# Attention on one core: the full exponential goes to SBUF in place of PSUM, with three buffers of lower parts

## The diff under test

ScalarE writes the full exponential to a new SBUF tile, `p_full`, of which there is one. So ScalarE waits, ahead of writing it in step g, until the subtraction of step g-1 has read it. VectorE subtracts from `p_full`. The scores of step g wait for ScalarE's second exponential of step g-2 in place of the subtraction. `p_lo` has three buffers in place of four, and the subtraction of step g waits for the value products of step g-3 in place of g-4.

```diff
-        p_hi, p_lo = ([wide(latents[2 + a][:, D * b:D * (b + 1)]) for b in range(2)]
-                      + [wide(big[:, 2 * T + a * D:2 * T + (a + 1) * D]), sb(f"p_{n}3", [P, 2, 512], F32R)[:]]
-                      for a, n in enumerate(("hi", "lo")))
+        p_hi, p_lo = ([wide(latents[2 + a][:, D * b:D * (b + 1)]) for b in range(2)]
+                      + [wide(big[:, 2 * T + a * D:2 * T + (a + 1) * D])] for a in range(2))
+        p_hi.append(sb("p_hi3", [P, 2, 512], F32R)[:])
+        p_full = sb("p_full", [P, 2, 512])
...
-                        wait_from_one(pe, s["lo_made"], g - 1)
+                        wait_from_one(pe, s["raw_made"], g - 1)
...
-                        pe.matmul(ps[0:MV + 1, 7, :], vals[b][:, key_tile(j) + z, MV:2 * MV + 1], p_lo[g % 4][:, z, :],
+                        pe.matmul(ps[0:MV + 1, 7, :], vals[b][:, key_tile(j) + z, MV:2 * MV + 1], p_lo[g % 3][:, z, :],
...
-                    a.activation(src, src, ACT.Exp, scale=MSCALE).then_inc(s["raw_made"], 1)
+                    wait_from_one(a, s["lo_made"], g)
+                    a.activation(p_full[:], src, ACT.Exp, scale=MSCALE).then_inc(s["raw_made"], 1)
...
-                    wait_from_one(v, s["mixed"], g - 3)
-                    v.tensor_tensor(p_lo[g % 4], ps[:, 2 * (g % 2):2 * (g % 2) + 2, :], p_hi[g % 4].bitcast(F32),
+                    wait_from_one(v, s["mixed"], g - 2)
+                    v.tensor_tensor(p_lo[g % 3], p_full[:], p_hi[g % 4].bitcast(F32),
                                     ALU.subtract).then_inc(s["lo_made"], 1)
```

## The program it belongs to

```python
s = (jnp.einsum('bqhd,bkhd->bhqk', qn, k_nope)
     + jnp.einsum('bqhd,bkd->bhqk', qr, k_rope)).astype(jnp.float32) * scale
p = jax.nn.softmax(s, axis=-1).astype(v.dtype)
return jnp.einsum('bhqk,bkhd->bqhd', p, v)
```

## Baseline

| | |
|---|---|
| time, median of 2 runs | 3472.88 us (3472.21 to 3473.54) |
| the profiled execution's own time | 3470.6 us |
| its span | 3468.8 us |
| PE busy | 3330.2 us (96%) |
| DVE busy | 2281.6 us (66%) |
| ACT busy | 1630.0 us (47%) |
| POOL busy | 954.8 us (28%) |
| attention, first to last subtraction | from 837 to 1650 us of the span |

### Profiler output for the unedited kernel

How to read it: one execution, slowest core, us unless ns; L and a number is a source line. 1 busy time by engine, 2 the same in 40 slices (tenths; PEclk the granted TensorE clock), 3 DMA queues, 4 the chain that set the end, 5 groups by cost and what they waited for, 6 DMA issues and landing times. The chain is left out here.

```text
span 3468.8 us, 52282 instructions
## 1 busy us (share of the span) xinstructions
PE 3330.2 (96%) x19180; PEld 2875.2 (83%) x19180; DVE 2281.6 (66%) x3951; ACT 1630.0 (47%) x2114; POOL 954.8 (28%) x534
## 2 busy tenths in 40 slices
PE   8999989997999999999899599999999999999997
PEld 7888878885777777777788489999999999999996
DVE  5444457766888888887788855555555555555578
ACT  2111134444777777787444323333333333333477
POOL 2000000004888888888122100011111111111112
PEclk9999999998999999999999799999999999999998
DMA  5223447767223332220344245555555555555676
GB/s 180 99 104 115 142 169 244 262 242 209 40 66 72 68 66 54 41 45 15 126 163 151 104 143 170 176 175 175 168 163 171 175 167 164 172 175 175 210 257 224
DMA packets 350293, 506.17 MB, mean 146 GB/s; under 512 B 108384, under 2 KB 244448, under 8 KB 344912
## 3 DMA queue, kind: packets, MB, share of 16 engines
q1 hardware_dynamic: 336784, 457.39, 40.8%
q0 software_dynamic: 13088, 47.06, 5.8%
q10 hardware_dynamic: 288, 0.00, 0.0%
HBM read 366.03 MB, written 138.36 MB: 145 GB/s over the span
## 5 line engine op out<-in xcount | busy, mean ns | idle before, releaser
L64 PE MATMUL psum<-xeT_hi,w_hi 128*128 128x320 f32 x2048 | 634.7, 310 | 0.0
L66 PE MATMUL psum<-xeT_hi,w_lo 128*128 128x320 f32 x2048 | 633.1, 309 | 0.0
L65 PE MATMUL psum<-xeT_lo,w_hi 128*128 128x320 f32 x2048 | 633.0, 309 | 0.0
L2717 DVE TENSOR_TENSOR w_lo<-shared,w_hi 128x2048 fp32r<-128x2048 f32 x190 | 427.6, 2284 | 32.3 <-ACT w_hi L2552 32.2
L2552 ACT ACTIVATE w_hi<-shared 128x2048 fp32r<-128x2048 f32 x192 | 358.2, 1907 | 186.9 <-PE psum L66 186.9
L64 PEld LDWEIGHTS psum<-xeT_hi,w_hi 128*128 128x128 f32 x2048 | 384.4, 188 | 0.9
L65 PEld LDWEIGHTS psum<-xeT_lo,w_hi 128*128 128x128 f32 x2048 | 384.5, 188 | 0.6
L66 PEld LDWEIGHTS psum<-xeT_hi,w_lo 128*128 128x128 f32 x2048 | 384.5, 188 | 0.0
L2364 POOL DMA_INDIRECT xe<-x,idx_next x48 | 76.8, 1599 | 927.2 <-DVE gate_next L2749 860.7
L1573 DVE TENSOR_REDUCE mx<-psum 128x1 f32<-128x1024 f32 x256 | 311.3, 1219 | 23.9 <-PE psum L1372 20.6
L2781 DVE TENSOR_TENSOR h<-gated,psum 128x320 f32<-128x320 f32 x128 | 62.2, 486 | 330.9 <-PE psum L66 296.6
(11 more groups left out here) (445 smaller groups left out, 7848.6 us busy)
## 6 DMA issues: line engine op xcount, KB each, us to landing
shared<-in_w_gate SPq DMA_DIRECT2D x64, 1024.0 KB, 5.1
shared<-in_w_up SPq DMA_DIRECT2D x64, 1024.0 KB, 9.4
shared<-in_w_down SPq DMA_DIRECT2D x64, 1024.0 KB, 5.1
xT<-xaT SPq DMA_DIRECT2D x20, 1024.0 KB, 6.4
rec<-rec SPq DMA_DIRECT2D x20, 768.0 KB, 3.6
shared<-rec SPq DMA_DIRECT2D x20, 768.0 KB, 5.2
shared<-in_x SPq DMA_DIRECT2D x20, 512.0 KB, 5.4
cq_hi<-xT SPq DMA_DIRECT2D x20, 512.0 KB, 6.2
```

The source lines that it names most:

```text
L64: pe.matmul(out, a[0], b[0], start=first, stop=False)
L65: pe.matmul(out, a[0], b[1], start=False, stop=False)
L66: return pe.matmul(out, a[1], b[0], start=False, stop=last)
L2717: v.tensor_tensor(w_lo[n % 4][:], raw[n % 4], w_hi[n % 4][:].bitcast(F32), ALU.subtract).then_inc(s["lo_made"], 1)
```

## Forecast, written ahead of the run

TensorE was taken to set the pace before; with the change, GpSimd's 691 us and 272 subtractions of 1.2 us (326 us) stand in line, 1017 us for 815: +202 us, 3675 us, range 3605 to 3735.

## Timing with the edit

The edit cost 7.0% of the run time.

The kernel after takes 3717.24 us (median of 2 runs, 3716.91 to 3717.57), the kernel before 3472.88 us. The ratio is 1.0704, with a 95% interval of 1.0686 to 1.0721: slower by 7%. The profiled execution of after took 3716.91 us, its span is 3715.1 us.

What follows compares the result with a forecast made beforehand.

Steps and rivals of the forecast that it cites:

- What bounds before: Attention stage: TensorE sets the pace, busy 198.81 of 200 us, so refilling score banks one subtraction earlier gives little.
- the forecast's alternative without a collision: GpSimd proceeds unhindered beside the subtraction, short VectorE waits hide behind TensorE: 3465 us; a time within 2% got 0.10.
- No saving in the instruction: VectorE's subtraction keeps its size: 1.22 us from PSUM, an estimated 1.2 us with two SBUF inputs.
- The single buffer is bearable: ScalarE's second exponential waits for the preceding subtraction: 1.0 + 1.2 us in a period of 3.0, bearable.
- The collision, read from a stretched multiply: VectorE's subtraction with two SBUF inputs and GpSimd's additions exclude each other, as a 0.42 us multiply taking 1.14 us suggested.
- The sum: Attention stage: GpSimd's 691 us and 272 subtractions of 1.2 us in line, 1017 us in place of 815; 3675 us total.
- Handing over costs something, overlap at block ends gives something back: Between GpSimd and VectorE taking turns in attention: a cost and a gain, neither given a size, leaving +202 us.

## Review

### Why the kernel got slower, and where the prediction stood

**The main cause.** The subtraction now reads both inputs from SBUF, and GpSimd's additions read SBUF as well; the two exclude each other for the length of an instruction. Shown by: changing only the subtraction's first input to an SBUF tile in the kernel before gave 3719.04 us against 3472.16; adding the new wait of ScalarE and taking one of the four lower-part buffers away, with the full exponential still in PSUM, gave 3472.55 us; and with memsets in place of GpSimd's additions, as long but reading nothing, the changed kernel took 3470.64 us. In the trace of the changed kernel 200 of 272 subtractions are stretched, and each ends 1.08 or 1.09 us after the GpSimd instruction during which it began.

**What bounds before: right.** The prediction said that TensorE sets the pace and that releasing score banks earlier gives little. TensorE was busy 198.81 of 200 us in the stage, and nothing could be gained there. The earlier release of the score banks brought nothing that could be measured: the changed kernel with memsets on GpSimd has it and is at 1.0001 of before. That also measures the forecast's alternative without a collision, put at 3465 us: 3470.64 us.

**No saving in the instruction: right.** The subtraction was estimated at 1.2 us from SBUF; undisturbed it takes 1207 ns, against 1.22 us from PSUM.

**The single buffer is bearable: right.** The prediction put ScalarE's chain (wait for the preceding subtraction, then write) at 2.2 us in a period of 3.0. With the wait and three lower parts alone, the exponential still in PSUM, ScalarE waited 4.8 us for subtractions in the whole run. In the changed kernel it waits 267.7 us, but writing the full exponential to four buffers instead of one took 3708.77 us against 3717.24, a difference that the intervals leave open.

**The collision, read from a stretched multiply: right.** The prediction read it from a VectorE multiply of two SBUF inputs, about 0.42 us by its size, that took 1.14 us next to a GpSimd addition, and from the mean of 659 ns over its 40 like. The subtractions met the same rule, as the 200 stretched ones show. It works both ways: 76 of GpSimd's 512-column instructions went from 1.16 us (median) to 2.14 us.

**The sum: right within its range, by two terms that were off against each other.** The prediction put GpSimd's 691 us and 272 subtractions of 1.2 us in one line, 1017 us in place of 815, and 3675 us in all; the time is 42 us above that. (Its "about 3.6 us per step" should be 3.7 by its own sum, 1017 / 272; the total does not use it.) I merged the intervals of the changed kernel's GpSimd additions (and its other two-operand instructions) and of VectorE's subtractions as the timeline lists them. Between 839 and 1894 us at least one of them was under way for 967 us and none for 89 us. The same merging of the kernel before gives 742 and 72 us. So the loss is in the time of the two engines together, which grew by 225 us, and the prediction's sum had taken away the time in which neither works, which did not shrink:

- The subtraction was priced too high: it adds (967 - 691) / 272 = 1.0 us to the line, not 1.2. Part of it runs beside the other's work: the stretched ones ended 1.08 us after the instruction that held them up, not 1.21. With GpSimd's 691 us kept, that is 50 us less.
- "Handing over costs something, overlap at block ends gives something back" was the step that failed: the two were taken to cancel. Handing over cost nothing that the trace shows, and there remained 89 us in which neither worked, a term that the sum put at nothing. Of these, 27 us lie within 4 us of the start of a finished block's transposes. The two corrections together, 89 - 50 = 39 us, are most of the miss of 42. That the miss is no larger is luck.

The timeline of the changed kernel at the end of a block of queries shows how both come to stand still:

```profile
1212.81 3.22 DVE L1593 TENSOR_TENSOR ckv_lo<-p_full,ckv_hi 128x1024 fp32r<-128x1024 f32 x1
...
1215.95 1.21 DVE L1575 TENSOR_REDUCE mx<-psum 128x1 f32<-128x1024 f32 x1
...
1217.17 2.14 DVE L1593 TENSOR_TENSOR w_then_q<-p_full,w_then_q 128x1024 fp32r<-128x1024 f32 x1
...
1217.21 0.66 PE L1425 MATMUL psum<-const,o_a 128*128 128x128 f32 x4 [2.10 <-DVE mx L1575]
...
1219.45 1.02 ACT L1466 ACTIVATE p_hi<-psum 128x1024 fp32r<-128x1024 f32 x1 [0.62 <-PE psum L66]
...
1220.55 2.47 POOL L1550 TENSOR_TENSOR krT<-krT,p_hi 128x1024 f32<-128x1024 f32 x1 [2.32 <-ACT p_hi L1466]
```

A stretched subtraction (3.22 us) delays the maxima behind it in VectorE's program order. TensorE's transposes of the finished block, which share PSUM banks with them, wait 2.10 us for the maxima, the next scores come after the transposes, the next exponential after the scores, and GpSimd's next addition after that. The subtraction of 1217.17 ended at 1219.31, the addition began at 1220.55: for 1.24 us nobody used what both had been fighting for. TensorE's waits for maxima (L1575) come to 341 us over the run (138.7 + 75.6 + 71.2 + 55.9, matmuls and weight loads, which partly overlap), against 31 us before. This chain is read from the trace; no run took the maxima away, so its share of the 89 us is not shown by itself. Nor is that of TensorE's clock, which fell (see the last part): 27 of the 89 us lie in stretches at the lower clock. What makes up the rest stays open.

### What to carry to other kernels

Before an operand is moved from PSUM to SBUF, count the SBUF inputs of the VectorE instruction that reads it, and look what GpSimd reads at that time. If both read SBUF with two inputs on VectorE's side, their times add up. Here GpSimd was busy for 85% of the stage and had no room for it. A stretched instruction in the trace before (a maximum or a mean far above what its size takes) was enough here to suspect it; it took runs with one operand changed to show it. And what two in-order engines take in turns is not busy all the time, so the sum of what each holds it for is a lower bound of the stage.

### What the runs showed that was not expected

GpSimd's memsets into SBUF left VectorE's subtraction of two SBUF inputs alone (1226 ns median), though they wrote 128 x 1024 elements beside it. In these kernels only GpSimd instructions that read SBUF held it up.

TensorE's granted clock fell in the stage, from 1.00 to 0.95, though the stage kept TensorE at 85% (896.55 of 1059 us). For the same matmuls it was busy 89 us longer than before (807.96 us), part of which is the clock. Windows of the changed kernel around another block's end:

```profile
1247.00:1252.00 5.00, 2.55 (x11) 1.70 (x12) 4.97 (x4) 2.49 (x4) 4.86 (x3) 1.00 0.60 133
1252.00:1256.00 4.00, 4.00 (x28) 3.14 (x28) 3.29 (x7) 2.15 (x4) 3.38 (x3) 0.62 0.02 4
```

After a stretch in which it was busy 2.55 of 5 us, its clock was 0.62 in the next one, a mix of full speed (2.4 GHz) and half (1.2 GHz). A pair of value matmuls took 1.06 us there and 0.63 us in the step before. So waits that come from two other engines slow TensorE's own work too. What this costs in all was not measured by itself.
